# Stick-breaking attention: scores issued one step ahead, sigmoids before copies, one background stream

## The chip, the cores and the metric

The kernel runs on one core of a Trainium2 chip. The metric is the device time of one execution in microseconds; the median of the runs counts.

## The reference, cut to what matters

The reference is a chain of three transformer-like blocks over a sequence of 1024 tokens of width 1024, in float32. The change touches only the third block's first attention, stick-breaking attention with eight heads of 64:

```python
z = einsum('bhqd,bkhd->bhqk', q_blk, k) * scale          # 128-query blocks
log_beta = log_sigmoid(z)
log_1m_beta = where(causal, log_sigmoid(-z), 0.0)
suffix = cumsum(log_1m_beta, reverse=True) - log_1m_beta
attn = where(causal, exp(log_beta + suffix), 0.0)
out = einsum('bhqk,bkhd->bqhd', attn, v)
```

The weight of a key is thus sigmoid(z) times the product of sigmoid(-z) over the keys that lie between it and the query. The queries, keys and values of every pair of heads are projections of the same normalised input h, and so are the queries of the sliding-window attention that follows.

## The kernel before

**Layout.** Activations lie transposed, 128 channels by 1024 tokens. A projection tile is 128 output channels: eight contraction steps of three products (the operands are split in a high and a low part: high x high, high x low, low x high), each for two halves of 512 tokens, so 48 matmuls of 512 columns. Weight tiles come by DMA into `raw` (two buffers); ScalarE makes `w_hi` and VectorE `w_lo` from it in `split_up_to(t)`, which handles all tiles up to t in the order of the stream. The SP queue loads tile t when `w_lo` of tile t-2 has been made; ScalarE splits tile t when TensorE is done with tile t-2.

**The stage.** `PAIRS` = 4 pairs of heads. For each pair `STICK` lists 12 steps e, each for both heads of the pair, with 128, 256, 384, 512, 512, 128, 512, 256, 512, 384, 512 and 512 keys (a query block of 128 and one piece of its keys, the keys in reverse order). d counts the 48 steps over all pairs. A step passes through the engines as follows:

- TensorE `stick_scores(d)` (L1174, for the first piece of a query block followed by two small bf16 products at L1180 that lower the masked keys) writes PSUM bank 4 for one head and 5 for the other. It waits for `act_beta` of the step before, since the sigmoids read these banks.
- ScalarE `stick_sigmoids(step)` (L2088, L2091): sigmoid(-z) into `sb_left`, sigmoid(z) into `sb_beta`; `step` counts heads, 2d and 2d+1. The first waits until VectorE has carried the product of the step before over (`dve_scol`).
- VectorE `stick_weights(step)` (L3100, L3104): a running product and a multiplication, then the carry for step+2.
- TensorE `stick_turn(step)` (L630) transposes the result into bank 6, up to four 128x128 turns; bank 6 is shared by both heads, so it waits for ScalarE's copy of the turn before.
- ScalarE `stick_turn(step)` (L2100) copies it to `sb_pt`.
- TensorE `stick_out(d)` (L1201) multiplies with the values and adds up in bank 7. It waits for the second head's copy.

TensorE is one step behind with turns and outputs: in step d it issues the scores of d and the turns and outputs of d-1. In between lie background matmuls (L1092) that a generator, `background(jobs)`, yields one at a time, and `run(rest, n)` takes n of them. For each of the first three pairs it holds the next pair's v, k and q (3 x 48 = 144), for the last the window queries of two pairs (96). The order of one step is

```python
            self.stick_scores(d)
            self.run(rest, 2)
            if d: self.stick_turn(2 * d - 2)
            self.run(rest, 4 if p < PAIRS - 1 else 2)
            if d: self.stick_turn(2 * d - 1)
            self.run(rest, 8 if p < PAIRS - 1 else 3)
            if d: self.stick_out(d - 1)
```

After step 5 of the first three pairs TensorE also transposes the next pair's values (`VTOK`). ScalarE's order of a step is the sigmoids of 2d, the copy of 2d-2, the sigmoids of 2d+1, the copy of 2d-1; behind it in steps 4, 6, 7, 10 and 11 come the next pair's values, value tokens, keys and queries (one copy of 1024 columns each) and tile splits. VectorE splits in steps 4, 7 and 11. The stage ends with the first window scores (L1215), which take `sb_q` again. The SP queue waits for the last scores of the third pair before it loads the window biases.

Of the kernel before, what the change touches and what calls it, by code (L numbers as in the profile page):

```python
# [168 lines left out]
class Signals:  # L169
# [27 lines left out]
    def on(self, name, *at):  # L197
        value = self.values[(name, *at)] if self.values else 1
        return self.semaphore(name), value
# [18 lines left out]
PAIRS = 4  # L218


def sb_tile(name, p):

    return B3 + 14 + p if name == "wq" else B3 + 2 + 3 * p + ("v", "k", "q").index(name)
# [257 lines left out]
def stick_chunks():  # L481


    out = []
    for qb in range(NCH):
        at, end = (NCH - 1 - qb) * CH, S
        for j in range(at, end, HALF):
            n = min(HALF, end - j)
            out += [(qb, hh, j, n, j == at, j + n == end) for hh in range(2)]
    return out  # L490


STICK = stick_chunks()

STICK_DONE = [i for i, (qb, hh, _, _, _, last) in enumerate(STICK) if last and hh == 1 and qb % 4 == 3]
class TensorProgram:
# [602 lines left out]
    def attention(self):  # L1099

        TURN, OUT, VTOK, MEAN = 2, 3, 5, 12
        m, n_pairs = self.m, len(STICK) // 2
        end = PAIRS * n_pairs
        self.q.wait_ge(*self.on("dve_sb_consts"))
        for d in range(end):
            p, e = divmod(d, n_pairs)
            own, other = ((2, 0) if p % 2 == 0 else (0, 2))
            if e == 0:
                if p < PAIRS - 1:
                    t = sb_tile("v", p + 1)  # L1110
                    rest = self.background([(t, own, ("act_svraw", p + 1)), (t + 1, other, ("act_sk", p + 1)),
                                            (t + 2, own, ("act_sq", p + 1))])
                else:
                    t = sb_tile("wq", 0)
                    rest = self.background([(t, 0, ("act_wq", 0)), (t + 1, 2, ("act_wq", 1))])
            self.stick_scores(d)
            self.run(rest, 2)
            if d:
                self.stick_turn(2 * d - 2)
            self.run(rest, 4 if p < PAIRS - 1 else 2)  # L1120
            if d:
                self.stick_turn(2 * d - 1)
            self.run(rest, 8 if p < PAIRS - 1 else 3)
            if d:
                self.stick_out(d - 1)
            if e == VTOK and p < PAIRS - 1:
                self.q.wait_ge(*self.on("act_svraw", p + 1))
                out = self.take(("pe_svtok", p + 1), own, 2, ("act_svtok", p + 1))
                self.transposes(out, m.svraw).then_inc(*self.to("pe_svtok", p + 1))
        self.window_scores(0)  # L1130
        self.run(rest, 6)
        self.stick_turn(2 * end - 2)
        for _ in rest:
            pass
        self.window_scores(1)
        self.stick_turn(2 * end - 1)
        self.stick_out(end - 1)
        rest = self.background([(sb_tile("wq", 2), 2, ("act_wq", 2))])
        for step in range(2, PAIRS * NCH + OUT):
            if step < PAIRS * NCH:  # L1140
                self.window_scores(step)
            if step == MEAN:
                self.q.wait_ge(*self.on("dve_sacc", PAIRS - 1, STICK_DONE[-1]))
                out = self.take(("pe_n6_mean",), 2, 2, ("act_n6_rstd", 1))
                self.means(out, "mean512", m.n6_acc, "pe_n6_mean")
                rest = self.background([(sb_tile("wq", 3), 2, ("act_wq", 3))])
            elif step >= 3 and step != MEAN + 1:
                self.run(rest, 3)
            if TURN <= step < PAIRS * NCH + TURN:
                self.window_turn(step - TURN)  # L1150
            if step >= 3 and step not in (MEAN, MEAN + 1):
                self.run(rest, 3)
            if step >= OUT:
                self.window_out(step - OUT)
# [9 lines left out]
    def stick_scores(self, d):  # L1164

        m, q, steps = self.m, self.q, (2 * d, 2 * d + 1)
        q.wait_ge(*self.on("act_sk", d // (len(STICK) // 2)))
        q.wait_ge(*self.on("act_sq", d // (len(STICK) // 2)))
        at = [divmod(step, len(STICK)) for step in steps]
        z = [self.take(("pe_sz", p, i), 4 + i % 2, 1, ("act_beta", p, i)) for p, i in at]  # L1170
        for hh, (p, i) in enumerate(at):
            qb, _, j, n, first, last = STICK[i]
            c = slice(64 * hh, 64 * hh + 64)
# [92 lines left out]
class ScalarProgram:  # L1266
# [758 lines left out]
    def attention(self):  # L2025
        TURN, OUT, MEAN = 2, 3, 12
        act, q, m, on = self.act, self.q, self.m, self.on
        n_pairs = len(STICK) // 2
        end = PAIRS * n_pairs
        for d in range(end):  # L2030
            p, e = divmod(d, n_pairs)
            for step in (2 * d, 2 * d + 1):
                self.stick_sigmoids(step)
                if d:
                    self.stick_turn(step - 2)
            if p < PAIRS - 1:
                t = sb_tile("v", p + 1)
                if e == 4:
                    self.stick_values(p + 1)
                    self.split_up_to(t + 2)  # L2040
                elif e == 6:
                    self.stick_tokens(p + 1)
                elif e == 7:
                    self.stick_keys(p + 1)
                    self.split_up_to(t + 3)
                elif e == 10:
                    self.queries("q", p + 1)
                elif e == 11:
                    self.split_up_to(t + 4)
            elif e == 7:  # L2050
                self.queries("wq", 0)
                self.split_up_to(sb_tile("wq", 2))
        act.preload_act_table_set("natural_log_exp_and_others")
        self.stick_turn(2 * end - 2)
        self.window_exp(0)
        self.stick_turn(2 * end - 1)
        self.window_exp(1)
        q.wait_ge(*on("pe_sz", PAIRS - 1, len(STICK) - 1))
        self.queries("wq", 1)
        self.split_up_to(sb_tile("wq", 3))  # L2060
        for step in range(2, PAIRS * NCH + OUT):
            if step < PAIRS * NCH:
                self.window_exp(step)
            if step < PAIRS * NCH + TURN:
                self.window_turn(step - TURN)
            if step >= OUT:
                self.window_out(step - OUT)
            if step == 11:
                q.wait_ge(*on("pe_wscore", 0, NCH - 1))
                self.queries("wq", 2)  # L2070
                self.split_up_to(B3 + 18)
            elif step == MEAN:
                self.rsqrt(m.place[("pe_n6_mean",)], m.y[:, 7, :], EPS, ("pe_n6_mean",), ("act_n6_rstd",))
            elif step == 22:
                q.wait_ge(*on("pe_wscore", 1, NCH - 1))
                self.queries("wq", 3)
                self.split_up_to(B3 + 19)
            elif 23 <= step < 27:
                k = step - 23
                q.wait_ge(*on("dve_n6_scaled", k))  # L2080
                act.activation(m.h_hi[:, k, :], m.y[:, k, :], ACT.Copy).then_inc(*self.to("act_y_hi3", k))
# [174 lines left out]
class VectorProgram:  # L2256
# [767 lines left out]
    def attention(self):  # L3024
        OUT, NORM = 4, 1
        dve, q, m, on, to = self.dve, self.q, self.m, self.on, self.to
        n_pairs = len(STICK) // 2
        end = PAIRS * n_pairs
# [6 lines left out]
        for d in range(end):  # L3035
            p, e = divmod(d, n_pairs)
            done = 2 * d - 3
            self.stick_weights(2 * d)
            self.stick_done(done)
            self.stick_weights(2 * d + 1)  # L3040
            self.stick_squares(done)
            t = sb_tile("v", p + 1)
            if p < PAIRS - 1:
                if e == 4:
                    self.split_up_to(t + 2)
                elif e == 7:
                    self.split_up_to(t + 3)
                elif e == 11:
                    self.split_up_to(t + 4)
            elif e == 7:  # L3050
                self.split_up_to(sb_tile("wq", 2))
        q.wait_ge(*on("sinks_loaded"))
        for step in range(PAIRS * NCH + OUT):
# [15 lines left out]
            if 23 <= step < 27:  # L3069
                k = step - 23  # L3070
# [5 lines left out]
            if 24 <= step < 28:  # L3076
                k = step - 24
# [560 lines left out]
```

## Time and profile before

| what | value |
|---|---|
| median of 3 runs | 3034.12 us (3027.88 to 3034.16) |
| span of the profiled execution | 3026.2 us |
| TensorE busy | 2886.9 us, 95% |
| VectorE busy | 1925.9 us, 64% |
| ScalarE busy | 1297.1 us, 43% |
| mean granted TensorE clock | 0.983 |

The span goes from the first to the last instruction of one execution that the profiler took; its time as the metric counts it is not recorded beside it, so the distance of 7.9 us to the median is all there is for what lies around the span. Times in the profile are microseconds from the start of the span, and durations of single instructions overlap on an engine. The stick-breaking stage runs from about 1832 to 2104.

### The profile page before, as it was taken

What the parts mean: (1) busy time and instruction counts of PE and PEld (TensorE: products, weight loads), DVE (VectorE), ACT (ScalarE), POOL (GpSimd) and SP (SyncE); (2) the same over time, 40 slices, a digit from 0 to 9 for tenths busy, and PEclk for the clock granted to TensorE, in tenths of its full rate; (3) what the DMA queues carried; (4) which work ended last, traced back from release to release, by engine and by line L of the source; (5) the groups of instructions that cost most, each with busy time, mean ns of one, the idle gap of its engine ahead of it and who ended that gap; (6) DMA issues with size and microseconds to landing.
All of it is one profiled execution on the core that took longest, in us unless ns stands there. A gap on an engine that the chain in (4) does not pass through costs nothing.

```text
span 3026.2 us, 35602 instructions
## 1 busy us (share of the span) xinstructions
PE 2886.9 (95%) x14338; PEld 2236.9 (74%) x14338; DVE 1925.9 (64%) x2829; ACT 1297.1 (43%) x2025; POOL 0.4 (0%) x5
## 2 busy tenths in 40 slices
PE   8999999999999998999999989999898999999997
PEld 7787777788888876777766866665576888888884
DVE  5543449777777767776685664667767755555556
ACT  4224425344434445454547354555634433233324
POOL 0000000000000000000000000000000000000000
PEclk9999999999999999999999999999899999999998
DMA  4211111111211111111110110000001111111111
GB/s 156 75 55 46 32 51 40 49 54 45 63 49 51 47 56 37 41 35 42 36 35 27 43 35 29 22 29 22 22 22 35 56 43 63 49 56 51 54 49 70
DMA packets 48833, 141.72 MB, mean 47 GB/s; under 512 B 12790, under 2 KB 16670, under 8 KB 48542
## 3 DMA queue, kind: packets, MB, share of 16 engines
q1 hardware_dynamic: 48670, 139.45, 14.7%
q8 instruction: 114, 1.87, 0.2%
q14 instruction: 49, 0.40, 0.0%
HBM read 135.16 MB, written 9.77 MB: 48 GB/s over the span
## 4 chain that ended last, share of the span: by engine, by line
PE 80%; DVE 10%; ACT 6%; issue 4%; DMA 0%; SPq 0%; DVEq 0%; ACTq 0%
PE psum L864 24%; PE psum L533 16%; PE psum L904 14%; PE psum L1092 10%; PE psum L566 4%; PE psum L630 2%; PE psum L1174 1%; PE psum L1201 1%; DVE residual L2285 1%; PE psum L1029 1%; PE psum L1008 1%; PE psum L625 1%; PE psum L680 1%; DVE mlp_ta L2601 1%; DVE residual L2716 1%
## 5 line engine op out<-in xcount | busy, mean ns | idle before, releaser
L2222 ACT ACTIVATE w_hi<-w_raw 128x512 fp32r<-128x512 f32 x288 | 179.9, 625 | 318.5 <-DVE w_raw L3365 192.8
L2716 DVE TENSOR_TENSOR residual<-residual,psum 128x1024 f32<-128x1024 f32 x176 | 213.9, 1220 | 138.2 <-PE psum L904 138.0
L864 PE MATMUL psum<-h_hi,w_hi 128*128 128x512 f32 x640 | 249.1, 389 | 0.1
L864 PE MATMUL psum<-h_lo,w_hi 128*128 128x512 f32 x640 | 249.0, 389 | 0.0
L864 PE MATMUL psum<-h_hi,w_lo 128*128 128x512 f32 x640 | 249.0, 389 | 0.0
L533 PE MATMUL psum<-h_hi,w_hi 128*128 128x512 f32 x752 | 240.7, 401 | 4.9 <-DVE w_lo L2270 3.6
L904 PE MATMUL psum<-mlp_act_hi,w_hi 128*128 128x512 f32 x704 | 220.1, 394 | 14.4 <-DVE residual L2716 8.8
L533 PE MATMUL psum<-h_hi,w_lo 128*128 128x512 f32 x752 | 232.5, 390 | 0.0
L533 PE MATMUL psum<-h_lo,w_hi 128*128 128x512 f32 x752 | 231.9, 390 | 0.0
L3388 DVE TENSOR_TENSOR w_lo<-w_raw,w_hi 128x512 fp32r<-128x512 f32 x288 | 197.6, 687 | 38.3 <-ACT w_hi L2222 38.2
L904 PE MATMUL psum<-mlp_act_hi,w_lo 128*128 128x512 f32 x704 | 218.5, 392 | 0.0
L904 PE MATMUL psum<-mlp_act_lo,w_hi 128*128 128x512 f32 x704 | 217.9, 391 | 0.0
L2270 DVE TENSOR_TENSOR w_lo<-w_raw,w_hi 128x1024 fp32r<-128x1024 f32 x104 | 126.9, 1221 | 138.8 <-ACT w_hi L1280 138.4
L1092 PE MATMUL psum<-h_hi,w_lo 128*128 128x512 f32 x576 | 203.6, 413 | 0.0
L1092 PE MATMUL psum<-h_hi,w_hi 128*128 128x512 f32 x576 | 194.9, 418 | 5.0 <-ACT y L1292 2.4
L864 PE MATMUL psum<-mlp_t_hi,w_hi 128*128 128x512 f32 x480 | 187.9, 391 | 0.1
L864 PE MATMUL psum<-mlp_t_hi,w_lo 128*128 128x512 f32 x480 | 186.9, 389 | 0.0
L864 PE MATMUL psum<-mlp_t_lo,w_hi 128*128 128x512 f32 x480 | 186.8, 389 | 0.0
L1092 PE MATMUL psum<-h_lo,w_hi 128*128 128x512 f32 x576 | 185.1, 401 | 0.0
L533 PEld LDWEIGHTS psum<-h_hi,w_hi 128*128 128x128 f32 x752 | 139.7, 188 | 40.3 <-issue 9.3
L904 PEld LDWEIGHTS psum<-mlp_act_hi,w_hi 128*128 128x128 f32 x704 | 131.8, 189 | 47.3 <-DVE residual L2716 14.3
L533 PEld LDWEIGHTS psum<-h_hi,w_lo 128*128 128x128 f32 x752 | 141.4, 188 | 30.1
(425 smaller groups left out, 5426.5 us busy)
## 6 DMA issues: line engine op xcount, KB each, us to landing
w_raw<-in_weights SPq DMA_DIRECT2D x228, 512.0 KB, 3.5
residual<-in_x_t SPq DMA_DIRECT2D x8, 512.0 KB, 8.8
out_t<-residual SPq DMA_DIRECT2D x8, 512.0 KB, 3.0
rel_copies<-rel_rows SPq DMA_DIRECT2D x8, 480.0 KB, 6.0
na_bias<-rel_copies SPq DMA_DIRECT2D x8, 240.0 KB, 4.4
band_copies<-band_rows SPq DMA_DIRECT2D x8, 192.0 KB, 6.0
ret_rotary<-in_rotary SPq DMA_DIRECT2D x1, 1024.0 KB, 12.4
swa_bias<-band_copies SPq DMA_DIRECT2D x4, 256.0 KB, 2.7
```

The costliest lines, as they stand in the source:

```text
L533: ins = self.pe.matmul(out[:, s], w[:, k, at:at + P], src(k, low)[:, s], start=(k == 0 and part == 0), stop=(k == n_k - 1 and part == 2))
L566: ins = pe.matmul(out[j][:, s], w[:, k, :], self.h(k, low)[:, s], start=(n == 0 and part == 0), stop=(n == KD - 1 and part == 2))
L625: self.pe.matmul(out[:, s], self.m.c(ones), src[:, s], start=True, stop=True).then_inc(*self.to(*told, half))
L630: ins = self.pe.transpose(out[:, b * P:(b + 1) * P], src[:, at:at + P], self.m.c("ident"))
L680: ins = pe.matmul(out[:, s], w[:, k, :], self.h(k, low)[:, s], start=(k == 0 and part == 0), stop=(k == KD - 1 and part == 2))
L864: ins = self.pe.matmul(out[bank[j]], w[:, k, :], x(k), start=(j in emptied and k == 0 and part == 0), stop=(k == 3 and part == 2), skip_gr ...
L904: ins = self.pe.matmul(out[:, s], w, x[:, k, s], start=(k == 0 and part == 0), stop=(k == 1 and part == 2))
L1092: ins = self.pe.matmul(out[:, s], w[:, k, :], self.h(k, low)[:, s], start=(k == 0 and part == 0), stop=(k == KD - 1 and part == 2))
L2222: self.act.activation(dst, m.block_source(plan, n), ACT.Copy).then_inc(*self.to("mw_hi_" + name, n))
L2270: self.dve.tensor_tensor(self.m.w_lo[:, n % 2, :], self.m.raw[:, n % 2, :], self.m.w_hi[:, n % 2, :].bitcast(F32), ALU.subtract).then_inc( ...
L2716: self.dve.tensor_tensor(x, x, self.m.place["down", t, n], ALU.add).then_inc(*self.to("dve_down", t, n))
L3388: self.dve.tensor_tensor(lo, src, hi.bitcast(F32), ALU.subtract).then_inc(*self.to("mw_lo_" + name, n))
```

## The change

TensorE issues the scores of step d+1 in step d, between the second turn and the outputs; the scores of step 0 go before the loop, and the last step issues the first window scores in their place. All eleven background tiles (v, k, q of three pairs and two tiles of window queries, 528 matmuls) become one generator, with the banks alternating as before. Each step takes a number of matmuls from three tables, a quarter of it (rounded down) before the first turn, between the turns and before the scores, and the rest before the outputs. Pairs 1 and 2 start eight matmuls ahead. The twelve matmuls that ran beside the last turns are gone from there. ScalarE does all four sigmoids of a step before both copies. VectorE splits tiles in steps 5, 8 and, from the second pair on, 0, in place of 4, 7 and 11; ScalarE's splits keep their places.

```diff
+BEHIND = (12, 17, 14, 12, 13, 7, 18, 11, 15, 11, 14, 8)
+RUN_AHEAD = (1, 1, 1, 1, 1, 0, 1, 0, 1, 0, 1, 0)
+LAST_BEHIND = (7, 9, 8, 7, 7, 8, 9, 6, 8, 6, 7, 6)
...
+        jobs = []
+        for p in range(1, PAIRS):
+            jobs += [(sb_tile("v", p), ("act_svraw", p)), (sb_tile("k", p), ("act_sk", p)), (sb_tile("q", p), ("act_sq", p))]
+        jobs += [(sb_tile("wq", 0), ("act_wq", 0)), (sb_tile("wq", 1), ("act_wq", 1))]
+        rest = self.background([(t, 2 * ((n + 1) % 2), emptied) for n, (t, emptied) in enumerate(jobs)])
+        self.stick_scores(0)
         for d in range(end):
             p, e = divmod(d, n_pairs)
...
-            self.stick_scores(d)
-            self.run(rest, 2)
+            some = LAST_BEHIND[e] if p == PAIRS - 1 else BEHIND[e] - (RUN_AHEAD[e] if p else 0)
+            self.run(rest, some // 4)
             if d:
                 self.stick_turn(2 * d - 2)
-            self.run(rest, 4 if p < PAIRS - 1 else 2)
+            self.run(rest, some // 4)
             if d:
                 self.stick_turn(2 * d - 1)
-            self.run(rest, 8 if p < PAIRS - 1 else 3)
+            self.run(rest, some // 4)
+            if d + 1 < end:
+                self.stick_scores(d + 1)
+            else:
+                self.window_scores(0)
+            self.run(rest, some - 3 * (some // 4))
             if d:
                 self.stick_out(d - 1)
...
-        self.window_scores(0)
-        self.run(rest, 6)
         self.stick_turn(2 * end - 2)
...
             for step in (2 * d, 2 * d + 1):
                 self.stick_sigmoids(step)
-                if d:
-                    self.stick_turn(step - 2)
+            if d:
+                self.stick_turn(2 * d - 2)
+                self.stick_turn(2 * d - 1)
...
+            if p and e == 0:
+                self.split_up_to(t + 1)
             if p < PAIRS - 1:
-                if e == 4:
+                if e == 5:
                     self.split_up_to(t + 2)
-                elif e == 7:
+                elif e == 8:
                     self.split_up_to(t + 3)
-                elif e == 11:
-                    self.split_up_to(t + 4)
-            elif e == 7:
+            elif e == 8:
                 self.split_up_to(sb_tile("wq", 2))
```

## Rows read from the trace of the kernel before

**Rows 1.** The chain that ended last: shares of the span by engine.

```profile
PE 80%; DVE 10%; ACT 6%; issue 4%; DMA 0%; SPq 0%; DVEq 0%; ACTq 0%
```

**Rows 2.** TensorE's waits, 1832 to 2104: releaser, us in total, times, longest.

```profile
PE psum L630 <- ACT sb_pt L2100: 6.2, 16, 1.1
...
PE psum L1092 <- ACT sb_vtok L2012: 1.2, 3, 0.4
```

**Rows 3.** Busy time by stretch: us, PE, PEld, DVE, ACT, POOL, clock, DMA.

```profile
2040.00:2104.00 64.00, 59.69 (x410) 37.00 (x410) 48.18 (x98) 36.41 (x88) 0.00 (x0) 1.00 0.07 20
```

**Rows 4.** TensorE's timeline, pair 0, step 5: start, duration, line.

```profile
1858.19 1.09 PE L1201 MATMUL psum<-sb_pt,sb_vtok 128*64 128x128 f32 x16
1859.21 0.49 PE L1174 MATMUL psum<-sb_k,sb_q 64*128 64x128 f32 x4
1859.63 0.73 PE L1092 MATMUL psum<-h_lo,w_hi 128*128 128x512 f32 x2
1860.20 0.60 PE L630 MATMUL psum<-common,sb_beta 128*128 128x128 f32 x4
1860.55 0.70 PE L1092 MATMUL psum<-h_hi,w_hi 128*128 128x512 f32 x2
1861.09 0.63 PE L1092 MATMUL psum<-h_hi,w_lo 128*128 128x512 f32 x2
1861.56 0.65 PE L630 MATMUL psum<-common,sb_beta 128*128 128x128 f32 x4
...
1863.42 0.61 PE L1092 MATMUL psum<-h_lo,w_hi 128*128 128x512 f32 x2
1863.96 1.09 PE L1201 MATMUL psum<-sb_pt,sb_vtok 128*64 128x128 f32 x16
```

**Rows 5.** TensorE's timeline, pair 0, steps 10 and 11 to the next pair.

```profile
1889.61 1.13 PE L1174 MATMUL psum<-sb_k,sb_q 64*128 64x512 f32 x4
1890.68 0.29 PE L1180 MATMUL psum<-sb_turned_b,sb_bar_b 128*128 128x128 bf16 x2
...
1894.63 1.13 PE L1174 MATMUL psum<-sb_k,sb_q 64*128 64x512 f32 x4
1895.69 0.66 PE L630 MATMUL psum<-common,sb_beta 128*128 128x128 f32 x4
...
1899.91 0.49 PE L1174 MATMUL psum<-sb_k,sb_q 64*128 64x128 f32 x4
```

**Rows 6.** TensorE's timeline, last pair: its start, turns, and its end.

```profile
2039.92 0.49 PE L1174 MATMUL psum<-sb_k,sb_q 64*128 64x128 f32 x4
...
2040.99 0.60 PE L630 MATMUL psum<-common,sb_beta 128*128 128x128 f32 x4
...
2042.34 0.66 PE L630 MATMUL psum<-common,sb_beta 128*128 128x128 f32 x4 [0.28 <-ACT sb_pt L2100]
...
2045.98 0.27 PE L630 MATMUL psum<-common,sb_beta 128*128 128x128 f32 x1
...
2046.68 0.33 PE L630 MATMUL psum<-common,sb_beta 128*128 128x128 f32 x1
...
2097.10 0.49 PE L1215 MATMUL psum<-swa_k,sb_q 64*128 64x128 f32 x4
```

**Rows 7.** TensorE's timeline, background before window scores.

```profile
2100.39 0.62 PE L1092 MATMUL psum<-h_lo,w_hi 128*128 128x512 f32 x2
2100.94 0.70 PE L1215 MATMUL psum<-swa_k,sb_q 64*128 64x256 f32 x4
```

**Rows 8.** TensorE's timeline, neighbourhood stage: outputs before background.

```profile
1502.59 0.69 PE L1029 MATMUL psum<-na_pt,na_vtok 128*64 128x64 f32 x16
1503.20 0.73 PE L1092 MATMUL psum<-h_hi,w_hi 128*128 128x512 f32 x2
```

**Rows 9.** ScalarE's timeline: table load in step 0, queries in step 10.

```profile
1834.32 1.28 ACT L2088 ACT_TABLE_LOAD   x1 [1.36 <-DVE sb_left L3087]
...
1893.62 1.07 ACT L2022 ACTIVATE sb_q<-psum 128x1024 f32<-128x1024 f32 x1
```

More of the change, by code:

```diff
@@ L1104, in attention @@
         self.q.wait_ge(*self.on("dve_sb_consts"))
+        jobs = []
[4 more added lines that the diff above has]
+        self.stick_scores(0)
         for d in range(end):
             p, e = divmod(d, n_pairs)
[L1107 to L1115, printed above, removed]
-            self.stick_scores(d)
-            self.run(rest, 2)
+            some = LAST_BEHIND[e] if p == PAIRS - 1 else BEHIND[e] - (RUN_AHEAD[e] if p else 0)
+            self.run(rest, some // 4)
             if d:
                 self.stick_turn(2 * d - 2)
-            self.run(rest, 4 if p < PAIRS - 1 else 2)
+            self.run(rest, some // 4)
             if d:
                 self.stick_turn(2 * d - 1)
-            self.run(rest, 8 if p < PAIRS - 1 else 3)
+            self.run(rest, some // 4)
[4 more added lines that the diff above has]
+            self.run(rest, some - 3 * (some // 4))
             if d:
@@ L1127, in attention @@
                 self.q.wait_ge(*self.on("act_svraw", p + 1))
-                out = self.take(("pe_svtok", p + 1), own, 2, ("act_svtok", p + 1))
+                out = self.take(("pe_svtok", p + 1), (2, 0)[p % 2], 2, ("act_svtok", p + 1))
                 self.transposes(out, m.svraw).then_inc(*self.to("pe_svtok", p + 1))
-        self.window_scores(0)
-        self.run(rest, 6)
         self.stick_turn(2 * end - 2)
```

## The prediction

> **What bounds the kernel now.** Read first the chain that ended last: four fifths of the span are matmuls on TensorE [rows 1]. Then the waits of the stage that the change touches, the stick-breaking attention: TensorE stands still there almost only for ScalarE's copies of the turned weights, before turns (L630) and before outputs (L1201, further rows of that view, 5.6 us), and briefly for the value tokens [rows 2]. Then the stage by engine: in its last 64 us TensorE is busy 60, VectorE 48, ScalarE 36, at the full 2.4 GHz [rows 3]. So TensorE sets the pace, and the two others have slack. What is to be costed is TensorE's own order: its waits, and the price of going from one kind of work to another. The start-to-start distances of the timeline give both; the "idle" column understates waits, since the ends of matmuls are modelled.
>
> **Prices** (B = background matmul, S = scores, T = turn, O = outputs; always start to start):
> - B inside a run: (1861.56 - 1861.09) / 2 = 0.23 us, and a B run that ends at a T pays nothing more. The first pair after another kind takes 0.54 instead of 0.45: 0.09 to enter a run. The last pair before O takes 0.54 too: 0.09 to leave towards O [rows 4].
> - T of 512 keys, followed by B: 0.35; O of 512: 1.02; S of 128: 0.42 [rows 4]; S of 512: 1.06, and the bar products behind it, where a block is the first of its row, 0.1 more [rows 5].
> - From the first T of a step to the second there is a floor, for both write one bank and ScalarE must copy it out between: 1.35 us at 512 keys, 0.70 at 128 [rows 6]; between these I take 0.22 for each 128, so 0.92 at 256 and 1.13 at 384. From the second T to O the same floor holds.
>
> **What TensorE loses before.** In the first three pairs a step has 14 B, so 144 are used up early in step 10. Steps 10 and 11 of pair 0 take 1899.91 - 1889.61 = 10.3 us [rows 5]. Their work: S 1.06 + 0.10 + 1.06, B 4 x 0.23 + 2 x 0.09, T 2 x 0.26 + 2 x 0.35, O 0.76 + 1.02, in all 6.3. So 4.0 are waits; three pairs 11.9. The token wait, 0.4 each [rows 2], 1.2. The last pair takes 2097.10 - 2039.92 = 57.2 [rows 6]. Its work, with its 36 blocks of 128 keys for each head: S 12 x 0.21 + 36 x 0.2125 + 8 bars, 11.0; B 84 x 0.2275, 19.1, entered 36 times, 3.2, left towards O 12 times, 1.1; T 6.3 and O 9.2, in proportion to size; 49.9. So 7.3 are waits. At the start 0.5 (below). Sum: 20.9 us, the most that can be won.
>
> **What the change adds.** (1) S leaves its place behind O and stands among B. The row O, S, B becomes O, B, S, B: one more entry and one more exit in each of 47 steps. The exit towards scores is shown once, at the end of the stage: the last pair before window scores takes 0.55 instead of 0.46 [rows 7]. Does B start sooner behind O than S does? The nearest row is in the neighbourhood stage, where sixteen output matmuls of 64 columns are followed by B after 0.61 [rows 8]; the timeline has 0.62 before transposes there, so no kind of follower is favoured. I take 0.18 a step: 8.5 us. (2) Steps 10 and 11 of three pairs now get B: four runs more per pair (12 x 0.09) and six exits (0.5). (3) Two runs at the end of the stage go: -0.3. Sum 9.8 us. The number of B (528), S, T and O is the same. The bounds of a switch are zero and this 0.18; the nearest row is for 0.18.
>
> **Which waits remain.** The run between the two T is now a quarter of the step's number, rounded down: k = 1 to 4, where it was 4 (last pair 2). TensorE needs T + 0.09 + 0.23 k and waits out the floor. At 512: k=1 waits 0.68, 2 waits 0.45, 3 waits 0.23, 4 none. At 384: k=1 0.56, 2 0.34, 3 0.12. At 256: k=1 or 2 up to 0.24; at 128, k=2 0.12. The turned blocks are those of the step before. Pair 0: 0.12, 0.23, 0.68, 0.45, 0.45, 0.12, 0.45 in steps 3, 4, 5, 7, 9, 10, 11, sum 2.5. Pairs 1 and 2: step 0 has 0.45, and step 3 only two B, so 3.2 each. Last pair, with k of 1 or 2 in every step: 5.7. Sum 14.6.
>
> The waits before O go, since B, S and B now lie between. But a new one comes from ScalarE's queue. In step 10 it copies the next pair's queries (1.07 us) [rows 9] as soon as the third tile is complete. Its last B is now the last of that step, behind the scores of step 11. Four sigmoids (0.49 apart each) and then the first copy of step 11 stand behind it. From the end of those scores: tile complete 1.5, copy 0.93, sigmoids 1.96: the first turned block of step 11 is copied at 4.4, not at 3.6. Its second T waits 0.9 more; three pairs 2.7. At the start, S of step 1 needs the sigmoids of step 0, which stand behind a table load that ends at 1835.6 [rows 9]; before, 14 B cover all but 0.5 us, now 9: 1.6. In the tail the last two T have only window scores between them: 0.4. Sum after: 14.6 + 2.7 + 1.6 + 0.4 = 19.3, against 20.9: 1.6 us won.
>
> **Costed at nothing.** The splits on VectorE move by one step because VectorE now runs one step ahead; its work of a 512 step is about 4.2 us in a step of 5 to 6. If a split were late, its tile's B would stand still; each tile is ready over a step before TensorE takes it up (the next pair's keys: split in step 0, used in step 3). Weight transfers follow the splits, with 10 us and more between them. The early scores of step d+1 wait until the sigmoids of step d have emptied their banks; these began when the scores of step d were done, nearly a whole step earlier, and take 2 us. ScalarE's order alone, four sigmoids and then two copies, costs nothing, for when the first T comes, 3 us behind S, four sigmoids (2 us) are done. The window bias load waits for the last scores of pair 2, issued a few us earlier: hidden in both.
>
> **Sum.** +9.8 - 1.6 = +8.2 us on the profiled span of 3026.2. The median of the runs is 3034.12, 7.9 above that span; I take that distance as unchanged: 3042 us.
>
> **Rivals.**
> - *Forecast, 0.50*: TensorE pays for each switch, and most waits come back at the floor between turns. 3042, 3038 to 3046.
> - *Switches cost nothing here, 0.27*: then only the waits differ, -1.6: 3032.5, no change. For it: S loads 64 rows where B loads 128, an order seen only once. Against it: [rows 4] and [rows 7]. The Trainium skill, "TensorE: Matmul & The Clock Gate", section "Step-by-step: what each phase is for", says that TensorE pulls a weight load ahead of running matmuls if row groups don't conflict or the background buffer is free; taken strictly, the next kind's weights are ready and this rival is the result. The trace speaks against it with 0.54 for 0.45.
> - *Other side, 0.09*: O carries a start gap towards S that it doesn't carry towards B. Sixteen output matmuls of 128 columns take 1.02 [rows 4], sixteen of 64 columns 0.61 [rows 8]: 0.41 goes with the width, 0.2 doesn't. If this 0.2 is the way from O to S, each of 47 steps saves it and the switches cost nothing: 3034.1 - 1.6 - 9.4 = 3023. It decides once a step saves over 0.1 net. Against it: in [rows 8] the follower is B, and the 0.2 is there all the same.
> - *ScalarE and VectorE fall behind, 0.14*: four sigmoids in front of both copies delay turns not only in step 11 but in steps 4 and 7, where values or keys and a split (2 us) come too. If each of some ten such steps costs 1 us more: 3052. Against it: their slack [rows 3].
>
> Faster by over 0.2% (6 us, about what a measurement of this kernel tells from no change; the three runs lie 6.3 apart): 0.11. Within: 0.27 and the lower edge of the forecast, 0.36. Slower: 0.53. Range: 3029 to 3050.
>
> **What would show it.** Distances in the new timeline: last B pair to S 0.55; O to B 1.02 and the pair after it 0.54; first to second turn at 512 keys 1.35 in nearly every step; no wait at O but the last; in step 11 of three pairs about 2.3 between turns. The stage (first scores to last output) grows from 270.8 to some 279. If the switches are free, it stays at 270; if it falls under 265, the price list is wrong.

## The result and the profile after

The changed kernel takes 3039.05 us (median of 8 runs, 3036.1 to 3041.03), the one before beside it 3030.62 (8 runs, 3025.89 to 3034.16). The ratio is 1.0027, with a 95% interval of 1.0018 to 1.0036: slower by 8.4 us (5.5 to 10.9), where 8 were forecast (3042 from 3034.12). The profiled span is 3038.0 us, and the time of the same execution is 3039.29: 1.3 us lie around a span. The 7.9 us between span and median before were therefore mostly the difference of one execution from the median, and no fixed addition.

TensorE's waits in the stage, 1832 to 2118 (engine, line, releaser; us in total, times, longest), answer to [rows 2]:

```profile
PE psum L634 <- ACT sb_pt L2105: 11.4, 24, 1.2
PE psum L1178 <- ACT sb_beta L2096: 1.5, 1, 1.5
...
PE psum L1205 <- ACT sb_pt L2105: 0.7, 1, 0.7
```

The waits before outputs (L1205, L1201 before) and for the tokens are gone but for the last one, those before turns (L634, L630 before) have nearly doubled, from 6.2 to 11.4 us, and there is one at the start of 1.5, where it was 0.4. The listed waits together hardly changed (14.9 before, 15.7 now), so they can't explain 8 us. The timeline of TensorE shows the rest; here is pair 0, steps 4 and 5 (start, duration), which answer to [rows 4] and [rows 7]:

```profile
1859.43 0.63 PE L1096 MATMUL psum<-h_hi,w_lo 128*128 128x512 f32 x2
1859.99 0.49 PE L1178 MATMUL psum<-sb_k,sb_q 64*128 64x128 f32 x4
1860.41 0.73 PE L1096 MATMUL psum<-h_lo,w_hi 128*128 128x512 f32 x2
1860.98 0.62 PE L1096 MATMUL psum<-h_hi,w_hi 128*128 128x512 f32 x2
1861.54 1.09 PE L1205 MATMUL psum<-sb_pt,sb_vtok 128*64 128x128 f32 x16
1862.56 0.50 PE L1096 MATMUL psum<-h_hi,w_lo 128*128 128x512 f32 x1
1862.90 0.60 PE L634 MATMUL psum<-common,sb_beta 128*128 128x128 f32 x4
1863.25 0.48 PE L1096 MATMUL psum<-h_hi,w_lo 128*128 128x512 f32 x1
1864.24 0.66 PE L634 MATMUL psum<-common,sb_beta 128*128 128x128 f32 x4 [0.51 <-ACT sb_pt L2105]
```

A background pair inside a run takes 0.46 or 0.47 from its start to the next (start to start, as everywhere below); before the scores it takes 0.56 (1859.43 to 1859.99), behind them 0.57, before the outputs 0.56. Behind the outputs one matmul takes 0.34 (1862.56 to 1862.90) instead of 0.23. Between the two turns of 512 keys stands one matmul, and they are 1.34 apart: the floor of [rows 6]. The turn and one matmul fill 0.67 of it, so 0.67 are lost, though the idle column says 0.51.

Step 11 of pair 0 answers to [rows 5]:

```profile
1900.65 0.60 PE L634 MATMUL psum<-common,sb_beta 128*128 128x128 f32 x4
1901.00 0.71 PE L1096 MATMUL psum<-h_hi,w_lo 128*128 128x512 f32 x2
1902.90 0.65 PE L634 MATMUL psum<-common,sb_beta 128*128 128x128 f32 x4 [1.19 <-ACT sb_pt L2105]
```

and ScalarE's timeline beside it, to [rows 9], says why the turns are 2.25 apart, not 1.35:

```profile
1899.38 1.02 ACT L2026 ACTIVATE sb_q<-psum 128x1024 f32<-128x1024 f32 x1 [2.62 <-PE psum L1096]
1900.30 0.59 ACT L2093 ACTIVATE sb_left<-psum 128x512 f32<-128x512 f32 x1
1900.77 0.60 ACT L2096 ACTIVATE sb_beta<-psum 128x512 f32<-128x512 f32 x1
1901.25 0.62 ACT L2093 ACTIVATE sb_left<-psum 128x512 f32<-128x512 f32 x1
1901.73 0.63 ACT L2096 ACTIVATE sb_beta<-psum 128x512 f32<-128x512 f32 x1
1902.20 0.65 ACT L2105 ACTIVATE sb_pt<-psum 128x512 f32<-128x512 f32 x1
```

The query copy waits 2.62 us for the last background matmul of its tile (L1096). The scores of step 11 had been issued at 1896.86, but their sigmoids start at 1900.30, behind the copy, and the turned block is copied at 1902.20, though it was turned at 1901.3.

In the profile of one line, TensorE's weight loads have their own entry: how long the load engine stood still before a group with nothing to wait for ("issue": us, times). First the scores and then the outputs, of the changed kernel:

```profile
L1178 PE MATMUL psum<-sb_k,sb_q x192: 272/588/694, 1833.1 to 2102.4; 64*128 64x512 f32 x96, 64*128 64x128 f32 x32, 64*128 64x256 f32 x32, 64*128 64x384 f32 x32
...
  issue: 17.2, 47
...
L1205 PE MATMUL psum<-sb_pt,sb_vtok x576: 272/273/325, 1844.4 to 2113.3; 128*64 128x128 f32 x192
...
  issue: 17.1, 47
```

The same lines of the kernel before, for the scores (L1174) and then the outputs (L1201):

```profile
  issue: 9.6, 47
...
  ACT sb_pt L2100: 17.8, 24
  issue: 10.2, 28
```

For the scores both views count 47 groups, and the load engine now stands still for 0.37 us before each instead of 0.20. For the outputs they count 47 against 28: before, many of the loads are listed under the wait for `sb_pt`. Before one group it is 0.36 in both, so nothing was added there.

The first and the last start in these views give a measure of the stage that is finer than the whole time: first scores to last outputs. Pairs 1 and 2 of the changed kernel do nearly the same work and take 71.88 and 71.85 us from their first scores to the next pair's, while the first scores of the twelve profiles start anywhere from 1830.2 to 1835.8, behind code that is the same in all. Before, the stage was 1832.2 to 2103.7, 271.5 us; now it is 1833.1 to 2113.3, 280.2. It grew by 8.7 us, about as much as the median. (The prediction's 270.8 and 279 end at the start of the last group of outputs; by that measure they are 270.8 and 279.3.) The 11.8 us between the two spans hold 3 us more, which lie ahead of the stage and behind it: 0.9 and 2.2.

One thing in these 271.5 us is neither a wait nor a switch. TensorE's granted clock was 1.00, or 2.4 GHz, in all of the changed kernel's stage, but in the kernel before it was half of that, 1.2 GHz, for about 3 us at the end of pair 1, right behind the waits of its steps 10 and 11. The first two rows are stretches as in [rows 3], the last two are of the timeline:

```profile
1965.00:1968.00 3.00, 1.24 (x8) 0.76 (x8) 2.38 (x5) 2.97 (x7) 0.00 (x0) 1.00 0.02 5
1968.00:1971.00 3.00, 2.88 (x23) 2.32 (x24) 2.91 (x4) 1.09 (x3) 0.00 (x0) 0.56 0.00 0
...
1968.12 1.81 PE L1201 MATMUL psum<-sb_pt,sb_vtok 128*64 128x128 f32 x16 [0.81 <-ACT sb_pt L2100]
1969.86 0.80 PE L1174 MATMUL psum<-sb_k,sb_q 64*128 64x128 f32 x4
```

These outputs take 1.74 where others take 1.02, the scores 0.73 for 0.42, the bar products and the pair behind them 0.5 more: 1.5 us in all. At an even clock the stage before is about 270.0 us, and the change costs it about 10.2, not 8.7. The same waits at the ends of pairs 0 and 2 had no such stretch behind them. Of the twelve profiles only that of e8 has another one in the stage. Whether other executions of the kernel before have it, no profile shows.

### The profile page after: what moved, and what is told of

It reads as the page before. It is cut to its first block, busy times and chain, and to the rows that moved or that the text cites. A ratio compares the mean times of both kernels' runs of the same rounds, so it can differ in the third digit from the quotient of the medians.

```text
span 3038.0 us, 35602 instructions
## 1 busy us (share of the span) xinstructions
PE 2898.0 (95%) x14338; PEld 2234.3 (74%) x14338; DVE 1924.9 (63%) x2829; ACT 1300.1 (43%) x2025; POOL 0.4 (0%) x5
## 4 chain that ended last, share of the span: by engine, by line
PE 80%; DVE 10%; ACT 6%; issue 4%; DMA 0%; DVEq 0%; ACTq 0%; SPq 0%
PE psum L868 23%; PE psum L537 16%; PE psum L908 14%; PE psum L1096 11%; PE psum L570 4%; PE psum L634 3%; PE psum L1178 1%; PE psum L1205 1%; DVE residual L2290 1%; PE psum L1033 1%; PE psum L1012 1%; PE psum L629 1%; PE psum L684 1%; DVE mlp_ta L2606 1%; DVE residual L2721 1%
## 5 line engine op out<-in xcount | busy, mean ns | idle before, releaser
L868 PE MATMUL psum<-h_lo,w_hi 128*128 128x512 f32 x640 | 249.0, 389 | 0.0
L537 PE MATMUL psum<-h_lo,w_hi 128*128 128x512 f32 x752 | 232.2, 390 | 0.0
L1096 PE MATMUL psum<-h_hi,w_lo 128*128 128x512 f32 x576 | 207.5, 416 | 0.0
L1096 PE MATMUL psum<-h_hi,w_hi 128*128 128x512 f32 x576 | 198.5, 419 | 3.5 <-ACT y L1296 2.0
L1096 PE MATMUL psum<-h_lo,w_hi 128*128 128x512 f32 x576 | 192.4, 406 | 0.0
## 6 DMA issues: line engine op xcount, KB each, us to landing
ret_rotary<-in_rotary SPq DMA_DIRECT2D x1, 1024.0 KB, 11.7
```

The costliest lines, as they stand in the source:

```text
L537: ins = self.pe.matmul(out[:, s], w[:, k, at:at + P], src(k, low)[:, s], start=(k == 0 and part == 0), stop=(k == n_k - 1 and part == 2))
L868: ins = self.pe.matmul(out[bank[j]], w[:, k, :], x(k), start=(j in emptied and k == 0 and part == 0), stop=(k == 3 and part == 2), skip_gr ...
L1096: ins = self.pe.matmul(out[:, s], w[:, k, :], self.h(k, low)[:, s], start=(k == 0 and part == 0), stop=(k == KD - 1 and part == 2))
```

## The experiments

Ratios are to the kernel before, run beside them. "Stage" is first scores to last outputs in the one profile of each kernel.

| kernel | stage, us | median, us | ratio, 95% interval |
|---|---|---|---|
| before | 271.5 | 3030.62 | |
| changed | 280.2 | 3039.05 | 1.0027 (1.0018 to 1.0036) |
| e1 scores beside outputs | 273.3 | 3030.48 | 1.0000 (0.9991 to 1.0009) |
| e2 long middle run | 267.7 | 3023.51 | 0.9967 (0.9955 to 0.998) |
| e3 queries later | 277.4 | 3034.57 | 1.001 (1.0001 to 1.002) |
| e4 old order on ScalarE | 279.4 | 3037.87 | 1.0023 (1.0014 to 1.0032) |
| e5 e1 and e2 | 261.4 | 3016.17 | 0.9954 (0.9939 to 0.9969) |
| e6 e5 and e4 | 257.6 | 3013.56 | 0.9947 (0.993 to 0.9964) |
| e7 before, one stream | 260.3 | 3017.63 | 0.9958 (0.9943 to 0.9972) |
| e8 scores of two heads cut | 330.7 | 3091.28 | 1.0201 (1.0185 to 1.0216) |
| e9 outputs cut | 294.4 | 3051.17 | 1.0072 (1.0055 to 1.0089) |
| e10 e6 with two runs | 255.4 | 3011.75 | 0.9946 (0.9931 to 0.996) |

**e1: one switch less.**

```diff
-            self.run(rest, some // 4)
+            self.run(rest, some - 2 * (some // 4))
...
-            self.run(rest, some - 3 * (some // 4))
             if d:
                 self.stick_out(d - 1)
```

> The changed kernel with one thing moved: the last run of background matmuls comes before the next step's scores, so scores and outputs stand side by side again and each step has three background runs, not four. Theory (a switch costs 0.18 us per step): the stage from first scores to last outputs falls by about 8 us, from 279.3 to about 271, and the kernel stands level with the one before (ratio 1.000, within 0.001). Rival (switches free, the loss is all waits at the turns, which this edit leaves alone or worsens slightly): the stage stays at 279 or more, ratio 1.0027.

Measured: stage -6.9 us, level with the kernel before. The run behind the second turn now passes straight to the scores, and these to the outputs:

```profile
1857.25 0.63 PE L1096 MATMUL psum<-h_hi,w_hi 128*128 128x512 f32 x2
1857.81 0.49 PE L1177 MATMUL psum<-sb_k,sb_q 64*128 64x128 f32 x4
1858.23 1.09 PE L1204 MATMUL psum<-sb_pt,sb_vtok 128*64 128x128 f32 x16
1859.26 0.50 PE L1096 MATMUL psum<-h_hi,w_lo 128*128 128x512 f32 x1
...
1863.75 0.28 PE L1183 MATMUL psum<-sb_turned_b,sb_bar_b 128*128 128x128 bf16 x2
1863.96 1.09 PE L1204 MATMUL psum<-sb_pt,sb_vtok 128*64 128x128 f32 x16
```

Scores to outputs 0.42, outputs to background 1.03: nothing is added between scores and outputs. Where the bar products stand between them, they take 0.21 and not 0.10, and that is so in 32 steps. A switch is here one exit from a background run and one entry into the next. One switch less in 47 steps is 47 x 0.2 = 9.4, less 32 x 0.11 = 3.5; the wait at the start is 0.6 shorter (0.9 for 1.5) and those before turns 0.8 (10.6 for 11.4): 7.3, and 6.9 were measured. This bears out the price of a switch.

**e2: the same matmuls, but enough of them between the turns.**

```diff
+MIDDLE = {128: 2, 256: 3, 384: 4, 512: 4}
...
-            self.run(rest, some // 4)
+            middle = min(some, MIDDLE[STICK[(2 * d - 2) % len(STICK)][3]]) if d else some // 4
+            part = (some - middle) // 3
+            self.run(rest, part)
             if d:
                 self.stick_turn(2 * d - 2)
-            self.run(rest, some // 4)
+            self.run(rest, middle)
```

The third run is `part` too, and the fourth takes what is left.

> The changed kernel with the same number of background matmuls per step, but the run between the two turns is 2, 3, 4, 4 long for turns of 128, 256, 384, 512 keys, where a quarter of the step's number stood. Theory (the floor between turns costs 14.6 us in the changed kernel, of which the wait behind the query copy remains): the stage falls by about 12 to 13 us to about 267, ratio to before 0.9985. Rival (the waits at the turns are only what the idle column shows, 11 us, and reappear elsewhere, for example before the outputs): the stage falls by less than 6 us, ratio 1.001 or more.

Measured: stage -12.5 us, and ratio 0.9967, faster than before. The turns of 512 keys stand as far apart as the floor asks, but with work between them:

```profile
1859.77 0.60 PE L636 MATMUL psum<-common,sb_beta 128*128 128x128 f32 x4
1860.12 0.71 PE L1098 MATMUL psum<-h_lo,w_hi 128*128 128x512 f32 x2
1860.67 0.62 PE L1098 MATMUL psum<-h_hi,w_hi 128*128 128x512 f32 x2
1861.13 0.64 PE L636 MATMUL psum<-common,sb_beta 128*128 128x128 f32 x4
```

The idle column of the changed kernel had listed 11.4 us before turns, of which 3.5 are left here, 7.9 less. The distances between first and second turns, less the work between them, fall from about 17.1 to 5.4, by 11.7: the column understates these waits by a third. The rest of the 12.5, about 0.8, is that in three steps of the last pair `part` is 0 and two runs vanish, with their switches. The whole time fell further than the stage (0.9985 was expected of the ratio); where, is not traced.

**e3: the query copy behind the sigmoids of step 11.**

```diff
                 self.stick_sigmoids(step)
+            if e == 11 and p < PAIRS - 1:
+                self.queries("q", p + 1)
...
-                elif e == 10:
-                    self.queries("q", p + 1)
```

> The changed kernel with the copy of the next pair's queries taken behind the sigmoids of step 11, not in front of them. Theory: the second turn of step 11 no longer waits 2.25 us behind the first but 1.35, in three pairs: stage -2.7 us, ratio to before 1.0018. Rival (the copy merely moves its delay to the scores of the next pair, which need the queries): stage unchanged within 0.5 us.

Measured: stage -2.8 us. In step 11 the second turn now comes 1.34 behind the first, and the next scores, which need the queries, don't wait:

```profile
1900.61 0.60 PE L634 MATMUL psum<-common,sb_beta 128*128 128x128 f32 x4
...
1901.95 0.66 PE L634 MATMUL psum<-common,sb_beta 128*128 128x128 f32 x4 [0.28 <-ACT sb_pt L2105]
...
1903.01 0.49 PE L1178 MATMUL psum<-sb_k,sb_q 64*128 64x128 f32 x4
```

**e4: ScalarE's old order alone.**

```diff
-            if d:
-                self.stick_turn(2 * d - 2)
-                self.stick_turn(2 * d - 1)
+                if d:
+                    self.stick_turn(step - 2)
```

> The changed kernel with ScalarE's order as before: sigmoids of one head, a copy, sigmoids of the other head, a copy. Theory: the order of the copies by itself is worth nothing to one microsecond, since the four sigmoids are done when the first turn comes; stage -1 us, with waits moved from turns to the scores, ratio 1.0023. Rival (the new ScalarE order is what loses): stage -5 us or more. Counter-rival (the new order is what saves): stage +3 us or more, because a copy waits for sigmoids again.

Measured: stage -0.8 us. Turns wait 8.7 instead of 11.4, scores 2.8 instead of 1.5. Two effects nearly cancel: in step 11 of three pairs the copy of the first turn no longer stands behind all four sigmoids, and the turns come 1.34 apart instead of 2.25, so these pairs are 0.8 or 0.9 us shorter each. The last pair, with its short steps, is 1.8 longer, and all the added waits of scores for sigmoids lie there. So ScalarE's new order is worth nothing here on balance, or costs a little.

**e5: e1 and e2 together.** The scores stand beside the outputs, and the run ahead of them takes all that is left.

```diff
             self.run(rest, middle)
...
-            self.run(rest, part)
+            self.run(rest, some - middle - part)
             if d + 1 < end:
                 self.stick_scores(d + 1)
...
-            self.run(rest, some - middle - 2 * part)
```

> Both edits together: scores beside outputs again (as in the first experiment) and the long run between the turns (as in the second). Theory (switches and turn floor are separate terms and add): 6.9 + 12.5 = 19.4 us off the changed kernel's stage of 280.2, so 261; since the four sigmoids now start later against the first turn, a few of the us come back as waits for the first turn's copy: 261 to 264, ratio to before 0.9955 to 0.997. Rival (the two edits win the same time, each frees the other's wait): 267, ratio 0.9975.

Measured: stage 261.4, 18.8 less than the changed kernel, against 6.9 + 12.5 = 19.4 alone. The two terms add to within 0.6 us: they are different things.

**e6: e5 with ScalarE's old order.** The edit is that of e4.

> As the run with both edits, and ScalarE's order as in the kernel before (sigmoids of one head, copy, sigmoids of the other, copy). Theory: with scores directly before the outputs, the first turn comes 1.5 to 2 us behind them, when only the first two of four sigmoids are done; the old order lets the copy in between, so the waits that the four sigmoids put in front of it go: about 5 us less than the run with both edits, stage 254 to 257, ratio to before 0.994. Rival (the order of ScalarE doesn't matter here either, as in the fourth experiment): within 1 us of the run with both edits.

Measured: stage 257.6, 3.8 less than e5, where 5 were expected. Here the old order of ScalarE is clearly the better one. TensorE's waits in the stage, 1830 to 2100, are all at its start and its end:

```profile
PE psum L1181 <- ACT sb_q L2029: 1.2, 1, 1.2
PE psum L1181 <- ACT sb_beta L2098: 0.9, 1, 0.9
PE psum L1232 <- ACT swa_pt L2125: 0.8, 1, 0.8
PE psum L1208 <- ACT sb_pt L2107: 0.7, 1, 0.7
PE psum L1245 <- DVE y L3122: 0.7, 1, 0.7
```

**e7: one part of the change nearly alone.** The kernel before, its order unchanged, with one background stream.

```diff
+STREAM = ((13,) * 8 + (14, 13, 13, 8), (12,) * 7 + (13,) * 4 + (8,), (12,) * 7 + (13,) * 4 + (8,), (6,) * 8 + (7,) * 4)
...
             self.stick_scores(d)
-            self.run(rest, 2)
+            self.run(rest, first)
...
-            self.run(rest, 4 if p < PAIRS - 1 else 2)
+            self.run(rest, 4 if p < PAIRS - 1 else 3)
...
-            self.run(rest, 8 if p < PAIRS - 1 else 3)
+            self.run(rest, some - first - (4 if p < PAIRS - 1 else 3))
```

`some` is the entry of STREAM, `first` is 2, in the last pair 1. The generator is the one of the changed kernel; the twelve matmuls beside the last turns stay. The last pair differs in one more thing, for three matmuls lie between its turns where two did.

> The kernel before with one part of the change alone: one background stream, spread evenly (12 to 14 matmuls in steps 0 to 10, 8 in step 11; 6 to 7 in the last pair, of which 3 between the turns), and scores, ScalarE and VectorE in the old order. Theory: of the 12 us that steps 10 and 11 lose, most is won, less 1.6 for the added switches, the waits before outputs in the last pair remain: stage -8 to -10 us from 271.5, ratio to before 0.997. Rival (filling the empty steps only moves the waits, since VectorE's products of the same step set the pace): stage within 3 us of 271.5.

Measured: stage 260.3, 11.2 less than before, ratio 0.9958. The four pairs give 1.4, 4.2, 4.3 and 1.3 of it, so the last pair's other spacing is worth 1.3 at most. 1.5 is the low clock of the kernel before, which this profile doesn't have. About 9.7 remain, and 8.4 of them lie in the first three pairs, whose steps 10 and 11 had held only four background matmuls. So the one stream is the part that wins, and it doesn't need scores one step ahead.

**e8: the switch doubled, in the middle of the scores.** One of the background matmuls behind the scores stands between the two heads' scores.

```diff
         for hh, (p, i) in enumerate(at):
+            if hh and rest is not None:
+                self.run(rest, 1)
             qb, _, j, n, first, last = STICK[i]
```

> The changed kernel with the suspected cost doubled: one of the background matmuls behind each step's scores now stands between the scores of the two heads, which is one more entry and one more exit per step and nothing else. Theory (0.18 us per pair of switches): stage +8.5 us to 288.7, ratio to before 1.0055. Rival (what costs is only the place of the scores between turn and outputs, not the switch): stage within 2 us of 280.2, ratio 1.0027.

Measured: stage +50.5 us. Neither theory. The timeline has the reason:

```profile
1911.41 1.12 PE L1181 MATMUL psum<-sb_k,sb_q 64*128 64x512 f32 x2
1912.46 0.49 PE L1096 MATMUL psum<-h_hi,w_hi 128*128 128x512 f32 x1
1912.89 1.12 PE L1181 MATMUL psum<-sb_k,sb_q 64*128 64x512 f32 x2
1913.94 0.73 PE L1096 MATMUL psum<-h_hi,w_lo 128*128 128x512 f32 x2
```

The scores of one head of 512 keys alone take 1.05 us, as long as those of both heads together [rows 5]. The two heads lie on different 64 rows, and side by side they run at once. Cutting them costs the second head in full, 0.21 + 0.2125 per 128 keys, 10.2 us in a pair and 40.7 in four, and 47 x 0.2 for the switch: 50.1. Of the 50.5 measured, about 1.7 is again a low clock (mean 0.83 from 1840 to 1850, behind the wait at the start), which leaves 48.8. The edit had changed two things, and this result doesn't tell the price of a switch by itself.

**e9: the switch doubled, in the middle of the outputs.** One of the matmuls before the outputs stands between their blocks.

```diff
         for b in range(n // CH):
+            if b == n // CH // 2:
+                self.run(iter(rest), 1)
```

> The changed kernel with one more switch that cuts no pair of concurrent matmuls: one background matmul is taken from the run before the outputs and stands in the middle of them (between key blocks), in the 39 steps whose outputs have two blocks or more. Theory (0.18 us for an entry and an exit): stage +7.0 us, from 280.2 to 287, ratio to before 1.005. Rival (a switch costs nothing by itself, what the scores in the middle cost is their own start): within 2 us of 280.2, ratio 1.0027 to 1.0033.

Measured: stage +14.2 us, twice what was expected, 0.36 for each of 39 cuts. The timeline of the step with sixteen outputs:

```profile
1895.55 0.66 PE L1209 MATMUL psum<-sb_pt,sb_vtok 128*64 128x128 f32 x8
1896.13 0.50 PE L1096 MATMUL psum<-h_hi,w_lo 128*128 128x512 f32 x1
1896.56 0.66 PE L1209 MATMUL psum<-sb_pt,sb_vtok 128*64 128x128 f32 x8
1897.15 0.74 PE L1096 MATMUL psum<-h_lo,w_hi 128*128 128x512 f32 x2
```

The single matmul takes 0.43, 0.20 more than inside a run: the switch. And two groups of eight outputs take 0.58 + 0.59 = 1.17 where sixteen take 1.02: the outputs have a fixed part of 0.15 of their own, which a cut pays again. 39 x 0.35 is 13.7, and the waits before turns are 0.7 longer (12.1 for 11.4).

**e10: one run less.** e6 with outputs and first turn side by side.

```diff
-            part = (some - middle) // 3
+            part = 0
```

> The best version so far (scores beside outputs, long middle run, old order of ScalarE) with its first background run joined to the last: outputs and first turn stand side by side, two runs per step. Theory (0.09 us to enter a run, nothing to leave it before a turn): 48 x 0.09 = 4.3 us less, less up to 1 us of new waits at the first turn, which now comes 1 us behind the scores: stage 257.6 - 3.5 = about 254, ratio to before 0.9935. Rival (the run between outputs and turn covers ScalarE's two sigmoids, and without it the first turn's copy is late in each step): stage 258 to 262.

Measured: stage 255.4, 2.2 less than e6 where 3.5 were expected, since a run behind outputs and turn starts 0.06 later than behind a turn alone. Ratio 0.9946 against 0.9947: the whole time doesn't tell the two apart. Both beat the changed kernel and the one before, the latter by 16 to 18 us.

## Why the prediction was right, point by point

- *TensorE sets the pace, costs are read start to start*: right. In e6 nothing in the stage waits but at its ends, in e10 one turn more (0.3), and the stage still takes 255 us and more. What is left is TensorE's work.
- *A switch costs 0.18 us*: right in kind, a little small. The timeline after shows about 0.10 to leave towards scores or outputs and 0.10 to 0.11 to enter behind them (0.08 to 0.09 behind turns and bar products), so 0.2 and not 0.18: about 1 us over 47 steps. Taking one pair of switches away (e1) gives 6.9 us back; 9.4 would be the switches alone, and the bar products in front of outputs take 3.5 of them, a price that the prediction didn't have. The rival that switches are free is refuted by e1, which changes the runs' number and not their length between turns. The loads show the same: their idle time before scores rose by 7.6 us, 0.16 in each of 47 groups, and for each group of outputs, which had background in front of it before too, it stayed at 0.36. The Trainium skill, "TensorE: Matmul & The Clock Gate", section "Step-by-step: what each phase is for", lets weight loads run ahead of matmuls in flight. The trace agrees for runs of one kind, where a load of 0.19 is hidden in 0.23, and not on the way to scores or outputs, where the load starts only when its matmul does, and about 0.10 is lost each time.
- *The other side (outputs followed by background save 0.2)*: refuted. 1.02 and 0.34 behind it in the changed kernel; the fixed part of 0.15 stays with the outputs whatever follows, as e9 shows.
- *The floor between turns*: right. Of 17.3 us foreseen between first and second turns (14.6 and 2.7), the distances in the changed kernel's timeline, less T + 0.09 + 0.23 k for each of 47 steps, give about 17.1. e2 takes 11.7 of them away by length of run.
- *The query copy in front of four sigmoids*: right; 2.25 us between the turns, where 2.3 were forecast, and e3 returns 2.8 for 2.7.
- *ScalarE and VectorE fall behind*: not seen beyond step 11. In steps 4 and 7 the sigmoids behind copies and splits start later, but no first turn waits.
- *Start and tail*: the table load leaves a wait of 1.5 before the scores of step 1, and the last outputs wait 0.7, as before.
- *Costed at nothing*: the splits, the weight transfers and the early scores. No wait for a split (`w_lo`) stands in the stage's list, and the early scores wait for no sigmoid after the start. In e4, with the old order of ScalarE, they do in five steps.
- *Sum*: +8.2 forecast, +8.7 in the stage, +8.4 in the medians. That the stage agrees to 0.5 us is in part luck. The prediction has no term for the 1.5 us of low clock in the profile of the kernel before; at an even clock it is 2 us short. About 1 of these is the size of the switch, the rest is not traced. The waits came out nearly as summed. Two of its sizes are off and cancel: it takes turns in proportion to their keys, 6.3 us in the last pair, where by the rows of each size they are 5.8, and outputs at 9.2, where they are 9.7.
- *The absolute time*: 3042 is 3 us too high, since its base was. 3034.12 was the median of three runs that lie 6.3 apart; over eight runs it is 3030.62. The forecast difference is what came true.

The order of e5, e6 and e10 was built from the same price list, and their stages came out within 2 us of what was expected (e6 and e10 both a little above). Where it missed by more, e8 and e9, a cut went through work that has a start of its own.

What stays open: what the fixed parts of scores (0.21) and outputs (0.15) are. They behave as an exposed weight load would, but no run changed the load by itself. VectorE's later splits and the early scores were never run alone either: whether scores one step ahead gain anything by themselves is not shown, only what their place in the middle of a run costs.

## What to carry to other kernels

Where one engine is the bound and its work interleaves kinds, count the switches: here each entry into a background run and each exit to scores or outputs cost 0.1 us, while the way to a turn was free, and taking the scores out of the middle of a run gave 7 us back, though they were still issued one step ahead. Spread filler by what must be covered between two steps that share a buffer (here four matmuls for a turn of 512 keys), not by equal parts, and put what is left in one piece. Parts of a change can pull against each other: one stream, evenly spread, won 11 us nearly alone (about 9.7 at an even clock), and the changed kernel as a whole lies 20 us behind it. And look at the granted clock of both profiles before putting a small difference down to the order of work.

## What the runs showed of the hardware that was not expected

- The float32 scores of two heads, with 64 rows each on different halves of the array and 512 keys, take 1.06 us for both, and those of one head alone take 1.05. The Trainium skill, "TensorE: Matmul & The Clock Gate", section "The mechanism", describes matmuls on different row groups as overlapping. The trace agrees. The price of pulling them apart is worked out above as about 41 of the 50 us that e8 lost.
- A group of outputs costs 0.15 us besides its 0.055 for each matmul, and it costs it again when it is cut in two.
- The idle column, built on modelled ends, says 0.28 and 0.51 where the start-to-start distances say 0.45 and 0.67.
